# Opening four feed-forwards on two token halves in turn, with the activations standing still in TensorE

## The chip, the cores and the metric

The kernel runs on one core of a Trainium2 chip. The metric is the device time of one execution in microseconds (us). TensorE is PE in the profile, VectorE DVE, ScalarE ACT, GpSimd POOL, and SyncE, which here only issues the weight loads, SP.

## What is computed

A two-layer transformer over 256 tokens of width 1024, everything in float32. Before each feed-forward the residual stream is updated and normalized, then modulated by two vectors worked out from a conditioning input:

```
y   = (previous layer's output)            # [256, 1024]
X   = X + gate * rms_norm(y)               # f0, f1, f2; in f3 without the norm of y
h   = rms_norm(X) * (1 + scale) + shift    # per column of the width
out = (silu(h @ Wg) * (h @ Wu)) @ Wd       # Wg, Wu: [1024, 2816], Wd: [2816, 1024]
```

There are four feed-forwards, f0, f1, f2 and f3. Ahead of f0, f1 and f3 stands an output projection (abo, cdo, o2); ahead of f2 stands f1.

## The kernel before, in words

The five engines run programs written by hand, one function each (`pe`, `act`, `dve`, `pool`, `sp`), and meet at counting semaphores. Each engine executes its instructions in the order in which its function writes them; an instruction that waits holds all that stand behind it on that engine.

**Products in three parts.** A float32 operand is split into a high part (a copy to the type fp32r, made by ACT) and a low part (operand minus high part, made by DVE). A product is the sum of high·high, low·high and high·low. The split activations are HH and HLo, 8 slices of 128 (width) x 256 (tokens); the split hidden values are HDH and HDL.

**Weights.** A plan lists 255 chunks of 1 MB, weight chunks and modulation chunks, in the order of use. SP loads them in that order into five buffers (L2168), each when the chunk five places before has been used. A weight chunk is two halves (units) of 128 x 1024; for each, ACT writes the high part (`high`, L996) and DVE the low part (`low`, L1433) into one of six slots. A modulation chunk is used up by DVE in two products with the conditioning vector (`gemv`, L1423). Every engine walks the same plan (`Walk`), so weight splits and modulation products stand at fixed places of DVE's queue. `next_weights(tag, n)` brings the first n units of a feed-forward up to date.

**A feed-forward** (`ffn`, L567 on PE). For j = 0 to 21 PE multiplies two weight halves (128 columns of Wg, 128 of Wu) with all 256 tokens: 48 products in which a 128 x 128 piece of weight stands and 256 columns of activations move. ACT takes silu, DVE multiplies (L1621), ACT and DVE split the result (L1624), and two j later the down product (`rows`, L513) adds 12 products of 512 columns to four accumulation banks, two for each half of 128 tokens. In f3 (tag in WIDE) j from 1 on moves high and low activations in one product of 512 columns. j = 0 runs slice by slice (k), as the slices of activations come.

**An opening** (the part that is changed). The four banks hold y, banks 0 and 1 for tokens 0 to 127, 2 and 3 for 128 to 255. `add_normed` (L1082 on ACT, L1547 on DVE): ACT sums the squares of each bank, DVE multiplies it by the gate row (`gated_bank`, L1539), both work out the root (`first_root`, `row_root`), DVE updates X (`new_rows`, L1544), ACT sums the squares of X (`row_sums`). `add_gated` (L1569) is the form without the norm of y. `modulate` on PE (L541) turns the eight slices of X for both halves (L556) and spreads 1/root over the partitions by a product with a diagonal matrix (`spread`); then, slice by slice, DVE scales the turned slice (L1502), ACT adds the shift while it writes the high part (L1044), and DVE writes the low part (L1497). `busy_wide(n)` issues n products of 512 columns whose result nobody reads, between these steps.

Of the kernel before, what the change touches and what calls it, by code (L numbers as in the profile page):

```python
# [11 lines left out]
WIDE = ("f3",)  # L12
# [178 lines left out]
def build(nc, xT, small, vecs, ssm, consts, firsts, WS, scratch, gates_out, out):  # L191
    fp32 = mybir.dt.float32
# [14 lines left out]
    with ctx:  # L207
# [70 lines left out]

        def grow(tag):

            if tag in ("f0", "f1", "f3"):
                return FB[:, :]
            return SC[:, 7168:8192] if tag == "f2" else sqf[:, 0:1024]

        def junk(tag, qt):

            return sqf[:, 1024:2048] if qt == 0 else sqf[:, 0:1024] if tag in ("ab", "f0", "f1", "f3") else FB[:, :]
# [124 lines left out]
        def pe(e):  # L412
# [153 lines left out]

            def ffn(tag, slow, gcol):  # L567
                def down(j):
                    key = (tag, "dn", j // 2)
                    wt = weight(key, j % 2)  # L570
                    w.wait_ge(*D.at(("hdl", tag, j)))
                    rows(tag, (HDH, HDL), j % 3, wt, j == 0, j == 21, [("down", tag, j), used(key, j % 2)])

                for j in range(22):
                    key = (tag, "in", j)
                    wide = tag in WIDE and j > 0
                    pair = [take((key, g)) for g in range(2)] if wide else [take((key, 0))] * 2
                    wt = [[x.rearrange("p (k n) -> p k n", k=8) for x in weight(key, 0)]]
                    if j == 0:
                        wt.append([x.rearrange("p (k n) -> p k n", k=8) for x in weight(key, 1)])  # L580
                        turns = [(g, k) for k in range(8) for g in range(2)]
                    else:
                        turns = [(g, k) for g in range(2) for k in range(8)]
                    for g, k in turns:
# [225 lines left out]
            modulate("f0", 32, (6, 4, 5, 4))  # L810
# [71 lines left out]
            modulate("f1", 80, (6, 4, 5, 4))  # L882
# [25 lines left out]
            modulate("f2", 104, (6, 4, 5, 4))  # L908
# [70 lines left out]
            modulate("f3", 152, (2, 2, 4, 4))  # L979
            ffn("f3", lambda j: None, 160)  # L980

        def act(e):
# [65 lines left out]

            def parts(tag, k, src, n=2):
                fn(HH[:, k:k + n, :], src, F.Copy).then_inc(*A.up(*[("hh", tag, k + i) for i in range(n)]))  # L1050
# [56 lines left out]
            def ffn(tag, slow, gcol):  # L1107
                e.preload_act_table_set("silu_and_others")
                for j in range(22):
                    key = (tag, "in", j)  # L1110
                    high(walk.weight(key, 0))
                    if j == 0:
                        high(walk.weight(key, 1))
                    walk.done(key, 0)
                    if j > 0:
                        high(walk.weight(key, 1))
# [5 lines left out]
                    if j > 1:  # L1122
                        w.wait_ge(*D.at(("hf", tag, j - 2)))
                    if tag in WIDE and j > 0:
# [5 lines left out]
                        if j > 1:  # L1130
                            w.wait_ge(*D.at(("hdl", tag, j - 2)))
# [122 lines left out]
            add_normed("f0", "abo", True)  # L1254
            modulate("f0", 24, 32)
# [75 lines left out]
            add_normed("f1", "cdo", True)  # L1331
            modulate("f1", 72, 80)
# [8 lines left out]
            def lags(j):  # L1341
                if j == 0:
# [12 lines left out]
            add_normed("f2", "f1", False)  # L1355
            modulate("f2", 96, 104)
# [49 lines left out]
            roots("f3")  # L1406
            modulate("f3", 144, 152)
# [3 lines left out]
        def dve(e):  # L1411
# [99 lines left out]

            def gate(tag, gcol, f, g):
# [55 lines left out]

            def add_gated(tag, name):  # L1569
                for qt in range(2):  # L1570
# [7 lines left out]
                    if tag == "f3" and qt == 0:  # L1578
                        next_weights(tag, 3)
# [14 lines left out]
            def ffn(tag, later, steps, after, row):  # L1594
                for j in range(22):
                    key = (tag, "in", j)
                    low(walk.weight(key, 0))
                    if j == 0:
                        low(walk.weight(key, 1))
                    walk.done(key, 0)  # L1600
                    if j > 0:
                        low(walk.weight(key, 1))
# [4 lines left out]
                    for _ in range(steps):  # L1607
                        next(later, None)
                    if tag in WIDE and j > 0:
# [148 lines left out]
            add_normed("f0", "abo", 32, S("nw")[:, 16:24], True)  # L1758
            modulate("f0", 24)
# [138 lines left out]
            add_normed("f1", "cdo", 80, S("nw")[:, 48:56], True)  # L1898
            modulate("f1", 72)
# [44 lines left out]
            add_normed("f2", "f1", 104, S("f1n"), False)  # L1944
            modulate("f2", 96)
# [95 lines left out]
            factors("f3", 152, S("f2n"))  # L2041
            add_gated("f3", "o2")
            modulate("f3", 144)
# [310 lines left out]
```

## Time and profile before

| what | value |
|---|---|
| runs of the kernel before | 1229.58, 1230.48, 1235.21 us (median 1230.48) |
| the profiled execution | 1230.09 us; its span 1228.2 us, granted TensorE clock 0.984 |
| PE busy | 1144.4 us, 93% |
| DVE busy | 948.5 us, 77% |
| ACT busy | 602.0 us, 49% |
| chain that ended last | PE 72%, DVE 16%, ACT 6%, DMA 4% |

Busy time of PE counts each product to its modelled end, so it is no measure of how well PE is used; the timeline, which gives each instruction's start, length and the idle time before it, says more. The openings of f0, f1, f2 and f3 lie at about 179, 500, 705 and 1025 us of the span.

### The profile page before, as it was taken

Reading aid. Unit: us, or ns where it says so; the run is one execution under the profiler, and the core shown is the slowest. Engines: PE = TensorE matmul, PEld = TensorE weight load, DVE = VectorE, ACT = ScalarE, POOL = GpSimd, SP = SyncE. Lnnn points to the kernel's source line nnn. Section 1 sums busy time; section 2 is a strip of 40 time slices with the busy share of each in tenths; the row PEclk is TensorE's granted clock in tenths of the full one; section 3 lists DMA queues with packets and bytes.
Section 4 is the critical chain, followed back from the end, with each engine's and each line's share of the span. In section 5 each row is a group of like instructions: output and inputs, shape, how many; then the busy total and the mean of one; then the engine's idle time right before and its main releaser. Section 6 shows DMA issues by size and latency. Waiting matters only on the chain.

```text
span 1228.2 us, 19517 instructions
## 1 busy us (share of the span) xinstructions
PE 1144.4 (93%) x8036; PEld 1026.6 (84%) x8036; DVE 948.5 (77%) x1638; ACT 602.0 (49%) x1055; POOL 77.1 (6%) x110
## 2 busy tenths in 40 slices
PE   2697899999999998999999999999999979999996
PEld 1696579899997996898998989999989968888885
DVE  5997758888777965788888678897776868777655
ACT  2435755443456457644444664444453265555553
POOL 1020000000000000285000000000000000000000
PEclk9999899999999999999999999999999999999998
DMA  9994235788982951377899637889723542666731
GB/s 374 364 390 166 94 138 194 303 325 283 336 323 72 409 223 58 118 270 261 319 242 361 224 123 285 312 279 330 299 94 119 108 181 88 225 253 259 182 124 35
DMA packets 41097, 280.74 MB, mean 229 GB/s; under 512 B 4768, under 2 KB 5296, under 8 KB 8240
## 3 DMA queue, kind: packets, MB, share of 16 engines
q1 hardware_dynamic: 37584, 269.27, 60.1%
q0 software_dynamic: 2416, 7.92, 2.0%
q10 hardware_dynamic: 1008, 2.30, 0.5%
q8 instruction: 63, 1.03, 0.3%
q14 instruction: 26, 0.21, 0.1%
HBM read 277.85 MB, written 1.10 MB: 227 GB/s over the span
## 4 chain that ended last, share of the span: by engine, by line
PE 72%; DVE 16%; ACT 6%; DMA 4%; issue 1%; SPq 0%; DVEq 0%; ACTq 0%
PE PS L419 71%; DVE LO L1433 5%; DMA raw<-WS 4%; DVE raw L1423 3%; ACT HI L987 2%; ACT SC L987 1%; DVE TMP L1502 1%; DVE HB L1497 1%; ACT SQ L987 1%; PE PS L642 1%; DVE TMP L1539 1%; ACT HB L987 1%; DVE X L1544 1%; DVE TMP L1774 1%; ACT RS L987 0%
## 5 line engine op out<-in xcount | busy, mean ns | idle before, releaser
L419 PE MATMUL PS<-HB,HI 128*128 128x256 f32 (+1 forms) x3160 | 650.3, 299 | 26.1 <-ACT HB L987 18.4
L419 PEld LDWEIGHTS PS<-HB,HI 128*128 128x128 f32 x3160 | 512.0, 193 | 52.5 <-ACT HB L987 20.9
L419 PE MATMUL PS<-HB,LO 128*128 128x256 f32 x1748 | 495.6, 284 | 0.0
L1433 DVE TENSOR_TENSOR LO<-raw,HI 128x1024 fp32r<-128x1024 f32 x340 | 406.1, 1231 | 93.5 <-ACT HI L987 93.2
L987 ACT ACTIVATE HI<-raw 128x1024 fp32r<-128x1024 f32 x340 | 338.4, 1047 | 92.5 <-PE PS L419 48.4
L419 PEld LDWEIGHTS PS<-HB,LO 128*128 128x128 f32 x1748 | 336.5, 193 | 2.9
L1423 DVE CUSTOM_DVE_ANT_0 raw<-raw,CB,SM 128x1024 f32<-128x1024 f32 x168 | 211.5, 1293 | 15.9 <-DMA raw<-WS 15.9
L987 ACT ACTIVATE HDH<-FB 128x256 fp32r<-128x256 f32 x88 | 36.8, 418 | 233.1 <-DVE FB L1621 209.5
L419 PE MATMUL PS<-HI,HDH 128*128 128x512 f32 x352 | 140.2, 398 | 0.0
L419 PE MATMUL PS<-HI,HDL 128*128 128x512 f32 x352 | 139.4, 396 | 0.0
L419 PE MATMUL PS<-LO,HDH 128*128 128x512 f32 x352 | 139.1, 395 | 0.0
L419 PE MATMUL PS<-HI,HB 128*128 128x512 f32 (+2 forms) x352 | 90.3, 345 | 7.0 <-DVE HB L1522 5.8
L419 PEld LDWEIGHTS PS<-HI,HDL 128*128 128x128 f32 x352 | 66.4, 189 | 16.0
L419 PEld LDWEIGHTS PS<-HI,HDH 128*128 128x128 f32 x352 | 66.4, 189 | 13.5
L1624 DVE TENSOR_TENSOR HDL<-FB,HDH 128x256 fp32r<-128x256 f32 x88 | 37.8, 429 | 51.6 <-ACT HDH L987 51.6
L419 PEld LDWEIGHTS PS<-LO,HDH 128*128 128x128 f32 x352 | 66.4, 189 | 12.9
L419 PEld LDWEIGHTS PS<-HI,HB 128*128 128x128 f32 x352 | 61.3, 191 | 17.1 <-ACT HB L987 6.4
L987 ACT ACTIVATE FB<-PS 128x256 f32<-128x256 f32 (+1 forms) x115 | 45.3, 394 | 57.8 <-PE PS L419 57.5
L419 PE MATMUL PS<-LO,HB 128*128 128x512 f32 (+2 forms) x176 | 60.2, 342 | 0.0
L987 ACT ACTIVATE SC<-PS 128x512 f32<-128x512 f32 (+3 forms) x57 | 31.0, 566 | 59.2 <-PE PS L419 48.8
L2064 POOL DMA_DIRECT2D gates_out<-GV x7 | 6.5, 922 | 542.9 <-DVE GV L1517 281.9
L419 PE MATMUL PS<-SC 128*64 128x256 f32 (+4 forms) x336 | 35.0, 355 | 2.7 <-DVE SC L1672 1.9
(234 smaller groups left out, 919.9 us busy)
## 6 DMA issues: line engine op xcount, KB each, us to landing
raw<-WS SPq DMA_DIRECT2D x255, 1024.0 KB, 5.4
SC<-scratch POOLq DMA_DIRECT2D x2, 1024.0 KB, 16.3
FB<-gates_out POOLq DMA_DIRECT2D x3, 512.0 KB, 4.5
SQ<-gates_out POOLq DMA_DIRECT2D x3, 512.0 KB, 9.1
X<-xT ACTq DMA_DIRECT2D x1, 1024.0 KB, 6.7
SC<-ssm POOLq DMA_DIRECT2D x2, 512.0 KB, 3.8
out<-TMP SPq DMA_DIRECT2D x4, 256.0 KB, 2.6
CB<-vecs SPq DMA_DIRECT2D x1, 512.0 KB, 6.4
```

The lines of the kernel that those rows point to most:

```text
L419: return e.matmul(o, l, r, start=start, stop=stop, skip_group_check=True)
L642: x = e.transpose(ps[:, n * 128:(n + 1) * 128], s[:, n * 128:(n + 1) * 128], C("ident"))
L987: return e.activation(o, a, f, **k)
L1423: e.tensor_tensor_reduce(x, x, CB[:, :], 1.0, S("mb")[:, c:c + 1], O.mult, O.add, MV[:, c:c + 1]) \
L1433: e.tensor_tensor(LO[:, s % HL, :], raw_half(j, h), HI[:, s % HL, :].bitcast(fp32), O.subtract).then_inc(*D.up(("lo", s)))
L1497: e.scalar_tensor_tensor(HLo[:, k, :], TMP[:, k, :], MV[:, sh + k:sh + k + 1], HH[:, k, :].bitcast(fp32), O.add, O.subtract).then_inc(*D.u ...
L1502: e.scalar_tensor_tensor(TMP[:, k, :], turned(k), AV[:, k:k + 1], RS[:, 3, :], O.mult, O.mult) \
L1539: e.tensor_tensor(gy[b // 2][:, c], PS[:, b, :], grow(tag)[:, c], O.mult).then_inc(*D.up(("gy", tag, b)))
L1544: e.scalar_tensor_tensor(X[:, qt, c], gy[qt][:, c], r_n[:, qt:qt + 1], X[:, qt, c], O.mult, O.add) \
L1624: e.tensor_tensor(HDL[:, j % 3, :], HF[:, j % 2, :], HDH[:, j % 3, :].bitcast(fp32), O.subtract) \
L1774: e.tensor_tensor(o, a, b, f).then_inc(*D.up(*ev))
L2064: e.dma_start(bass.AP(gates_out.tensor, n * 1024, [[1, 128], [128, 8]]), GV[:, :], allow_slow_non_contiguous=True) \
```

## The change

In the four openings f0 to f3 (not in those of the other layers) the halves of the tokens go through the opening one behind the other, and j = 0 and j = 1 of the feed-forward become one head:

- The first two weight chunks of each feed-forward are laid out on the host so that unit n holds, for slices k = 2n and 2n+1 of the width, 512 columns: 256 of Wg and 256 of Wu.
- On DVE, X of one half is multiplied by its 1/root as rows (`scaled_rows`), into the buffer gy. PE turns these rows (`turn_half`); the product with the diagonal matrix falls away. DVE scales and shifts each turned slice of 128 columns in one instruction, ACT copies the high part, DVE subtracts (`half_parts`), in steps of 2, 2 and 4 slices.
- On PE (`head`) a half's activations stand still and 512 weight columns move: 8 slices x 3 products for each half. The second half's turning is issued ahead of k = 6 of the first half. The result has tokens on the partitions; after silu and multiplication, PE turns it back (`turn_hidden`, between the two weight halves of j = 2), and the loop goes on from j = 2.
- The order on ACT and DVE is that of `add_halves`. With `late` (f0, f1) the second half's banks come after the first half's parts.
- The fillers, the table load of ACT and some first steps of side work (`slow`, `later`) move with it.

```diff
+            def turn_half(tag, qt):
+                for h in range(2):
+                    w.wait_ge(*D.at(("xr", tag, qt, h)))
+                    for k in range(4 * h, 4 * h + 4):
+                        i = e.transpose(turned_half(qt, k), gy[qt][:, k * 128:k * 128 + 128], C("ident"))
+                    i.then_inc(*P.up(("turned", tag, qt, h)))
+            def head(tag, sc, fill):
+                mods(sc + 8)
+                busy_wide(fill[0])
+                turn_half(tag, 0)
+                busy_wide(fill[1], HDH)
+                for qt in range(2):
+                    ps = take(("head", tag, qt))
+                    for k in range(8):
+                        if qt == 0 and k == 6:
+                            turn_half(tag, 1)
+                        key, half = head_unit(tag, k)
+                        wt = [x[:, k % 2 * 512:k % 2 * 512 + 512] for x in weight(key, half)]
+                        a = [x[:, k, half_cols(qt)] for x in (HH, HLo)]
+                        w.wait_ge(*A.at(("hh", tag, qt, k)))
+                        mm(ps[:, :], a[0], wt[0], k == 0, False)
+                        mm(ps[:, :], a[0], wt[1], False, False)
+                        w.wait_ge(*D.at(("hlo", tag, qt, k)))
+                        i = mm(ps[:, :], a[1], wt[0], False, k == 7)
...
@@ ffn on PE
-                for j in range(22):
+                for j in range(2, 22):
...
+                            if j == 2:
+                                turn_hidden(tag)
@@ the calls on PE
-            modulate("f0", 32, (6, 4, 5, 4))
+            head("f0", 32, (2, 0))
-            modulate("f1", 80, (6, 4, 5, 4))
+            head("f1", 80, (2, 2))
-            modulate("f2", 104, (6, 4, 5, 4))
+            head("f2", 104, (10, 4))
-            modulate("f3", 152, (2, 2, 4, 4))
+            head("f3", 152, (4, 4))
@@ ACT
+            def half_parts(tag, qt):
+                t3 = junk(tag, qt).rearrange("p (k n) -> p k n", k=8)
+                for n, m in half_steps:
+                    w.wait_ge(*D.at(("t", tag, qt, m - 1)))
+                    fn(HH[:, n:m, half_cols(qt)], t3[:, n:m, :], F.Copy) \
...
+            def add_halves(tag, name, normed, late):
...
+                squares_of(0, 1)
+                output_root(0)
+                if late:
+                    next_weights(tag, 1)
+                else:
+                    squares_of(2)
+                row_sums(tag, 0)
+                first_root(tag, 0, x_)
+                if late:
+                    next_weights(tag, 3)
+                else:
+                    squares_of(3)
+                    output_root(1)
+                half_parts(tag, 0)
+                next_weights(tag, 4)
+                if late:
+                    squares_of(2, 3)
+                    output_root(1)
+                row_sums(tag, 1)
+                first_root(tag, 1, x_)
+                e.preload_act_table_set("silu_and_others")
+                half_parts(tag, 1)
@@ DVE
+            def scaled_rows(tag, qt):
+                for h in range(2):
+                    c = slice(h * 512, h * 512 + 512)
+                    w.wait_ge(*D.at(("x", tag, qt, h)))
+                    e.tensor_scalar(gy[qt][:, c], X[:, qt, c], r_n[:, qt:qt + 1], -0.5, O.mult, O.mult) \
+                        .then_inc(*D.up(("xr", tag, qt, h)))
+            def half_parts(tag, qt, sh):
...
+                for i, (n, m) in enumerate(half_steps):
+                    for k in range(n, m):
+                        w.wait_ge(*P.at(("turned", tag, qt, k // 4)))
+                        e.tensor_scalar(t3[:, k, :], turned_half(qt, k), AV[:, k:k + 1], MV[:, sh + k:sh + k + 1],
+                                        O.mult, O.add).then_inc(*D.up(("t", tag, qt, k)))
+                    if i:
+                        lows(*half_steps[i - 1])
+                lows(*half_steps[-1])
+            def add_halves(tag, name, sh, sc, gain, normed, late):
...
+                factors(tag, sc, gain)
+                gated_rows(0)
+                gated_rows(1)
+                updated(0)
+                if late:
+                    next_weights(tag, 1)
+                else:
+                    gated_rows(2)
+                normed_rows(0)
+                if late:
+                    next_weights(tag, 2)
+                else:
+                    gated_rows(3)
+                half_parts(tag, 0, sh)
+                next_weights(tag, 4)
+                if late:
+                    gated_rows(2)
+                    gated_rows(3)
+                updated(1)
+                normed_rows(1)
+                half_parts(tag, 1, sh)
@@ ffn on DVE, ahead of the loop from j = 2
+                for n, (key, half) in enumerate(first_halves[tag]):
+                    use(key, half)
+                    if n % 2:
+                        qt = n // 2
+                        w.wait_ge(*A.at(("silh", tag, qt)))
+                        e.tensor_tensor(HF[:, qt, :], SIL[:, qt, :], bank(("head", tag, qt))[:, 256:512], O.mult) \
+                            .then_inc(*D.up(("hfh", tag, qt), ("free", ("head", tag, qt))))
```

## Rows read from the trace of the kernel before

**Rows 1.** The page's first part: busy us, share of the span, instructions.

```profile
PE 1144.4 (93%) x8036; PEld 1026.6 (84%) x8036; DVE 948.5 (77%) x1638; ACT 602.0 (49%) x1055; POOL 77.1 (6%) x110
```

**Rows 2.** Timeline of PE at f0, f1, f2, f3: start, us, instruction, [idle before].

```profile
178.82 1.52 PE L419 MATMUL PS<-HB 128*128 128x512 f32 x6
...
187.63 0.39 PE L419 MATMUL PS<-HB,HI 128*128 128x256 f32 x1 [1.50 <-ACT HB L987]
...
206.84 0.39 PE L419 MATMUL PS<-HI,HDH 128*128 128x512 f32 x1
...
500.36 1.52 PE L419 MATMUL PS<-HB 128*128 128x512 f32 x6
...
509.27 0.36 PE L419 MATMUL PS<-HB,HI 128*128 128x256 f32 x1 [0.67 <-ACT HB L987]
...
527.23 0.39 PE L419 MATMUL PS<-HI,HDH 128*128 128x512 f32 x1
...
705.02 1.55 PE L419 MATMUL PS<-HB 128*128 128x512 f32 x6
706.82 1.09 PE L556 MATMUL PS<-CN,X 128*128 128x128 f32 x8 [0.25 <-DVE TMP L1539]
...
713.40 0.35 PE L419 MATMUL PS<-HB,HI 128*128 128x256 f32 x1 [0.67 <-ACT HB L987]
...
731.36 0.39 PE L419 MATMUL PS<-HI,HDH 128*128 128x512 f32 x1
...
1024.90 0.61 PE L419 MATMUL PS<-HB 128*128 128x512 f32 x2
...
1031.54 0.36 PE L419 MATMUL PS<-HB,HI 128*128 128x256 f32 x1 [0.67 <-ACT HB L987]
...
1044.02 0.49 PE L419 MATMUL PS<-HB,HI 128*128 128x512 f32 x1 [0.21 <-DVE FB L1621]
```

**Rows 3.** PE's pitch: timeline of the projection ahead of f0; window of f2.

```profile
171.79 0.62 PE L419 MATMUL PS<-HI,HB 128*128 128x512 f32 x2
...
177.91 0.62 PE L419 MATMUL PS<-HI,HB 128*128 128x512 f32 x2
...
720.00:725.50 5.50, 5.50 (x48) 1.00 0.68 204
```

**Rows 4.** Timeline: PE's stalls in f0, f1; window: length, busy, clock, DMA.

```profile
229.30 0.39 PE L419 MATMUL PS<-HB,HI 128*128 128x256 f32 x1 [2.39 <-DVE LO L1433]
...
567.30 0.36 PE L419 MATMUL PS<-HB,HI 128*128 128x256 f32 x1 [1.67 <-DVE LO L1433]
...
230.40:233.70 3.30, 3.30 (x17) 0.50 1.01 425
```

**Rows 5.** Groups by form, DVE and ACT: busy us, mean ns of one.

```profile
L1433 DVE TENSOR_TENSOR LO<-raw,HI 128x1024 fp32r<-128x1024 f32 x340 | 406.1, 1231 | 93.5 <-ACT HI L987 93.2
...
L1423 DVE CUSTOM_DVE_ANT_0 raw<-raw,CB,SM 128x1024 f32<-128x1024 f32 x168 | 211.5, 1293 | 15.9 <-DMA raw<-WS 15.9
...
L1544 DVE SCALAR_TENSOR_TENSOR X<-TMP,NR,X 128x512 f32<-128x512 f32 x16 | 11.3, 749 | 0.3
...
L1658 DVE TENSOR_SCALAR SC<-SC 128x256 f32<-128x256 f32 x16 | 4.9, 348 | 0.1
...
L1989 DVE TENSOR_SCALAR TMP<-PS,SM 128x256 f32<-128x256 f32 x4 | 1.9, 479 | 0.1
...
L1522 DVE TENSOR_TENSOR HB<-TMP,HB 128x512 fp32r<-128x512 f32 x2 | 1.4, 692 | 1.4 <-ACT HB L987 1.4
...
L987 ACT ACTIVATE HB<-TMP 128x512 fp32r<-128x512 f32 x2 | 1.3, 630 | 2.6 <-DVE TMP L2023 2.6
```

**Rows 6.** Timeline of DVE in f2's opening, updates of X and the root.

```profile
703.21 1.42 DVE L1544 SCALAR_TENSOR_TENSOR X<-TMP,NR,X 128x512 f32<-128x512 f32 x2
...
707.43 1.42 DVE L1544 SCALAR_TENSOR_TENSOR X<-TMP,NR,X 128x512 f32<-128x512 f32 x2
...
710.47 0.27 DVE L1470 TENSOR_SCALAR NR<-NR 128x1 f32<-128x1 f32 x1 [0.40 <-ACT NR L987]
```

More of the change, by code:

```diff
@@ L565, in modulate, with turn_hidden @@
                     busy_wide(fill[3], HDH)
+            def turn_half(tag, qt):
[22 more added lines that the diff above has]
+                        i = mm(ps[:, :], a[1], wt[0], False, k == 7)
+                        if qt and k % 2:
+                            i.then_inc(*P.up(used(key, half), *([("head", tag, 1)] if k == 7 else [])))
+                    if not qt:
+                        i.then_inc(*P.up(("head", tag, 0)))
+                for qt in range(2):
+                    banks.give(("head", tag, qt))
+            def turn_hidden(tag):
+                ps = take(("hturn", tag))
+                for qt in range(2):
+                    w.wait_ge(*D.at(("hfh", tag, qt)))
+                    for n in range(2):
+                        i = e.transpose(ps[:, n * 256 + qt * 128:n * 256 + qt * 128 + 128],
+                                        HF[:, qt, n * 128:n * 128 + 128], C("ident"))
+                i.then_inc(*P.up(("hturn", tag)))
+                banks.give(("hturn", tag))
             def ffn(tag, slow, gcol):
@@ L1107, in ffn @@
             def ffn(tag, slow, gcol):
-                e.preload_act_table_set("silu_and_others")
-                for j in range(22):
+                for n, (key, half) in enumerate(first_halves[tag]):
+                    use(key, half)
+                    if n % 2:
+                        qt = n // 2
+                        w.wait_ge(*P.at(("head", tag, qt)))
+                        fn(SIL[:, qt, :], bank(("head", tag, qt))[:, 0:256], F.Silu).then_inc(*A.up(("silh", tag, qt)))
+                for j in range(2, 22):
                     key = (tag, "in", j)
                     high(walk.weight(key, 0))
-                    if j == 0:
-                        high(walk.weight(key, 1))
                     walk.done(key, 0)
-                    if j > 0:
-                        high(walk.weight(key, 1))
+                    high(walk.weight(key, 1))
                     walk.done(key, 1)
@@ L1567, in add_normed, with gated_rows, updated, normed_rows @@
                 spread(tag, 1)
+            def add_halves(tag, name, sh, sc, gain, normed, late):
+                def gated_rows(b):
+                    gated_bank(tag, name, b, normed)
+                    if normed:
+                        mean(tag + "y", b // 2, h_, (b % 2,))
+                def updated(qt):
+                    if normed:
+                        row_root(tag + "y", qt)
+                        new_rows(tag, qt)
+                    else:
+                        for h in range(2):
+                            c = slice(h * 512, h * 512 + 512)
+                            w.wait_ge(*D.at(("gy", tag, 2 * qt + h)))
+                            e.tensor_tensor(X[:, qt, c], X[:, qt, c], gy[qt][:, c], O.add).then_inc(*D.up(("x", tag, qt, h)))
+                def normed_rows(qt):
+                    mean(tag, qt, x_)
+                    row_root(tag, qt)
+                    scaled_rows(tag, qt)
+                factors(tag, sc, gain)
[9 more added lines that the diff above has]
+                    next_weights(tag, 2)
+                else:
+                    gated_rows(3)
[7 more added lines that the diff above has]
+                half_parts(tag, 1, sh)
             def add_gated(tag, name):
@@ L1594, in ffn @@
             def ffn(tag, later, steps, after, row):
-                for j in range(22):
+                for n, (key, half) in enumerate(first_halves[tag]):
+                    use(key, half)
+                    if n % 2:
+                        qt = n // 2
+                        w.wait_ge(*A.at(("silh", tag, qt)))
+                        e.tensor_tensor(HF[:, qt, :], SIL[:, qt, :], bank(("head", tag, qt))[:, 256:512], O.mult) \
+                            .then_inc(*D.up(("hfh", tag, qt), ("free", ("head", tag, qt))))
+                for j in range(2, 22):
                     key = (tag, "in", j)
                     low(walk.weight(key, 0))
-                    if j == 0:
-                        low(walk.weight(key, 1))
                     walk.done(key, 0)
-                    if j > 0:
-                        low(walk.weight(key, 1))
+                    low(walk.weight(key, 1))
                     walk.done(key, 1)
@@ L1606, in ffn @@
                         mods(row[0] + 8)
-                    for _ in range(steps):
+                    if j == 2:
+                        w.wait_ge(*A.at(("hdh", tag, 1)))
+                        e.tensor_tensor(HDL[:, 0:2, :], bank(("hturn", tag)).rearrange("p (j n) -> p j n", j=2),
+                                        HDH[:, 0:2, :].bitcast(fp32), O.subtract) \
+                            .then_inc(*D.up(("hdl", tag, 0), ("hdl", tag, 1), ("free", ("hturn", tag))))
+                    for _ in range(2 * steps if j < 4 else steps):
                         next(later, None)
-                    if tag in WIDE and j > 0:
+                    if tag in WIDE:
                         for g, o in enumerate((SIL[:, j % 2, :], HF[:, j % 2, :])):
@@ L2299 @@
             g, u, _ = ff[key[0]]
[L2300 to L2301 removed]
+            if key[2] < 2:
+                a = fm(np.concatenate([g[:, 0:256], u[:, 0:256]], 1)[key[2] * 512:key[2] * 512 + 512])
+            else:
+                c = slice(key[2] * 128, key[2] * 128 + 128)
+                a = tiles(np.concatenate([g[:, c], u[:, c]], 1))
         else:
```

79 lines of the change are left out of this document (44 added, 35 removed).

## Prediction

> **What bounds the kernel now.** I read the page first: TensorE (PE) is busy for 93% of the span [rows 1], so time is won only where PE waits or runs at half its clock, or where a queue that it follows (VectorE, DVE) is shortened. The change touches four places, where a token update ends and a feed-forward opens; so I next read PE's timeline there [rows 2]. In each group of three rows the first is the filler behind the last product of the layer before, the second the feed-forward's first product, the third the first product behind it that marks a known place (the first down product, which follows j=2; in the last group the start of j=2). The waits between layers are 8.81, 8.91, 8.38 and 6.64 us, filled with filler products and transposes. Two pitches turn the marks into the end of j=1: products of 512 columns come each 0.2267 us (27 between the two rows of the token update), those of 256 columns each 0.12 us (48 touch a window of 5.5 us, two of them only at its edges) [rows 3]; 48 of these are one j, 5.76 us. So j=0 and j=1 end at 201.08, 521.47, 725.60 and 1043.8.
>
> What follows an opening differs. In f0 and f1 PE later stands 2.39 and 1.67 us for a low weight half from DVE [rows 4]: there DVE is the bound, and PE time won ahead of that stall is waited away again. In f2 and f3 the only such entry is 0.21 us [rows 2]: PE is the bound, and what the opening wins or loses shows in full.
>
> **The change, part by part.** I call T the moment when DVE can begin on the first token half's turned rows, T1 the same for the second half.
>
> *Products.* 96 products of 256 columns (11.5 us) become 48 of 512 (10.9 us) [rows 3]; the 0.6 us is inside the sums below. If the new ones ran at a slower pitch, 0.01 us each would cost 0.5 us an opening.
>
> *DVE's work on one half.* Eight scale-and-shift steps of 128 columns out of PSUM, and three subtractions (256, 256, 512 columns). No row has the 128-column step. Bounds: the 256-column form out of PSUM takes 479 ns, the same operation out of SBUF 348 ns [rows 5]. An instruction that follows at once starts some 0.08 before the record of the last one ends (two updates of X of 749 ns take 1.42 us [rows 5, 6]); so 0.40 is the upper pitch, and half of 0.27, 0.13, the lower. I take 0.26 (the PSUM row less 128 columns), 2.1 us. The subtractions are one of 692 ns and two half as wide, some 0.43 each by estimate; ScalarE's copies (two narrow ones and one of 630 ns [rows 5]) alternate with them. Step by step: the first PE product can run at T+1.14, the last low part is there at T+4.1, DVE is free at T+4.0.
>
> *The first half (f2).* The update of X ends at 704.63 [rows 6]. From the end of such an update to the row root, DVE needs 1.62 us in the trace (708.85 to 710.47 [rows 6]), of which about 0.2 went to the other half's instructions: 1.4. The root takes 0.5 and the two scaled 512-column copies 0.88 (from 348 ns for 256), then comes one gating multiply: DVE is free at 708.1. PE has ten fillers (2.3 us) from 705.02 and four transposes (0.62, from eight in 1.09 [rows 2]): T=708.15, first product 709.3 instead of 713.40. By the same steps T is 179.95 and 501.5 in f0 and f1 (PE bounds: fillers 0.45, transposes), and 1027.1 in f3, where DVE's queue holds the multiply of bank 2 ahead of the first half's root and so waits for a product that ends 1.36 us before 1024.90.
>
> *The second half.* Here the change puts a wait: PE's queue holds the transposes of the second half ahead of k=6, and all 24 products of that half stand behind them. They wait for DVE, whose queue runs in this order: the first half's parts (T+4.0), the weight halves not yet split (one in f2, with a short wait for ScalarE: T+5.5; two of 1231 ns [rows 5] in the others: T+6.3), in f0 and f1 two gating multiplies (T+7.6), root and update of X (f2 T+7.4; f3 two additions, T+7.6; f0, f1 T+9.6), 1.4 to the root, 0.5, and 0.48 for the first scaled copy. PE may start the transposes at T+9.85 (f2), T+10.05 (f3) and T+12.05 (f0, f1); its first-half products k=0 to 5 are done at T+5.3 (f2) or T+6.65 (where the third weight half is late). So a **new gap** of 4.55, 3.4 and 5.4 us opens. Behind it stand eight transposes (0.94), k=6 and 7 (1.36, which cover the scale-and-shift of the second half) and 24 products (5.44): the head ends at T+17.6, T+17.8 and T+19.8. The transposes of the hidden values add 0.5.
>
> *Sum on PE at full clock*, against the ends of j=1 above: f2 726.25, 0.65 later; f3 1045.4, 1.5 later; f1 521.8, 0.3 later. f0 ends at 199.75, but its j=2 then waits: the gated product of the second half stands in DVE's queue behind the end of its parts (T1+4.1=196.8), four low weight halves (4.6), four modulation products of 1293 ns (4.8 with overlap [rows 5]) and the first gated product (0.4), about 207.0, while PE asks at 202.6. So j=2 ends at 210.4 and j=5 can start at 230.35, without the stall that held it to 229.30; that stall had also put the clock down for 3.3 us [rows 4], 1.65 us lost, so f0 comes out 0.6 ahead. In f1, DVE leaves its opening 1.65 us later, but is spared two round trips with ScalarE (the pairs of gated product and split for j=0 and 1), some 3.7 us: its stall of 1.67 us goes, and f1 is 1.4 ahead. Together: 0.15 us later, no change.
>
> *The clock.* Behind the stall of 2.39 us the granted clock was 0.50 for 3.3 us; behind that of 1.67 us it stayed up [rows 4]. The new gaps are longer than both. Each may cost 0 to 1.65 us; I take the middle, 0.95, because part of the low stretch can fall into the gap itself. That makes f0 0.35, f2 1.6 and f3 2.45 later, f1 0.4 ahead: **4.0 us more**. The Trainium skill (TensorE: Matmul & The Clock Gate, section "Why this matters for your kernels") advises against leaving gaps between bursts of matmuls, as they put the clock back to its lower level. By that rule all four gaps fall and the sum is the slower rival's; by the row of 1.67 us alone, it is 0.15. The trace agrees with it for 2.39 us.
>
> *What I cost at nothing.* The second table load of ScalarE moves ahead of the second half's copies, where ScalarE waits for DVE; if that cover went, 1.3 us an opening. GpSimd's loads and tables that wait for the updated X or the last low part of f1 start some 3 to 6 us later; DVE's first use of them stands behind the opening's splits, and without that cover f1 would lose what they are late. The weight loads on SP's queue follow the splits, which come earlier than before; no opening waits for them. The turned layout of the first two weight chunks is made on the host.
>
> The profiled execution took 1230.09 us, its span 1228.2; the median of the runs is 1230.48, 0.4 above. So 1230.48+4.0 gives 1234.5.
>
> **The rivals.**
> *The second half is hidden* (faster). If the scaled rows of the second half are ready at about T+5.3, PE runs through: each head ends 12.3 us behind its first product, at 721.6 in f2 (4.0 sooner) and 1040.6 in f3 (3.3 sooner). In f0 and f1 it would be 7.7 and 6.5, but DVE's bound takes most of it back; I leave 2 each. Sum 11.3 less: 1219. For it: PE begins 3.3 to 6.5 us sooner everywhere. Against: eight serial steps of DVE and ScalarE, all with rows, stand between.
> *The clock falls in each new gap* (slower). Place: ahead of the second transposes, four times. At 1.65 each, f0 is 1.05, f1 0.3, f2 2.3 and f3 3.15 later: 6.8, 1237.3; and if the low stretch lasts as long again in two of them, 3.3 more, 1240.6. It decides from a gap of about 2.4 us on. For it: the row of 2.39; against: part of the low stretch can pass in the gap.
> *The change does nothing* (the openings only swap one wait for another, with the clock up): 1230.6; it lies inside the forecast's case.
>
> **How the numbers follow.** A measurement of this kernel can tell about 0.5% (6.15 us) from no change. The forecast's case, 1230 to 1236.5, gets 0.45; the hidden half, 1219 to 1224, 0.23; the fallen clock, 1236.7 to 1241, 0.32. These are the chances of the same, faster and slower. Ends: the scale-and-shift at 0.13 instead of 0.26 would take 1 us out of every half, two an opening, which leads from the forecast towards 1226; at 0.40 it adds 1 us a half. The range 1221 to 1241 takes in these and leaves out the far part of the first rival.
>
> **What would show it.** Right: PE's first head product some 1.1 us behind its first transposes; a gap of 3 to 5.5 us on PE ahead of the second transposes, ended by DVE's scaled copy; a clock of 0.50 behind some of these gaps; heads that end within 2 us of the old j=1; in f0 a wait in j=2 for the gated product; the stalls for low weight halves gone. Wrong: a gap under 1.5 us there (then the first rival), a scale-and-shift far from 0.26, or DVE stalls in f1 that stay.

## The result, and the profile after

The changed kernel takes 1239.62 us (median of six runs, 1237.14 to 1244.29) against 1231.42 for the kernel before on the same chips: a ratio of 1.0062, 95% interval 1.0046 to 1.0078. By that ratio it is 7.6 us slower, where the forecast was 4.0 and the slower rival 6.8. A second series of it, run later, gave 1.0055 (1.0041 to 1.0070).

The page's first part, of after (it answers to [rows 1]):

```profile
PE 1137.7 (92%) x7823; PEld 1011.0 (82%) x7823; DVE 955.2 (77%) x1664; ACT 596.4 (48%) x1033; POOL 81.6 (7%) x110
```

PE is busy 6.7 us less than before, and the span of this execution is 7.8 us longer (1236.0): PE waits 14.5 us more. (Products at the low clock count as busy, so what the clock costs is not in that figure.) PE's timeline at the four openings shows where; columns as in [rows 2]. In each group the first row is the filler behind the layer before, the row of L583 the second half's transposes, the row of L617 the transposes of the hidden values inside j=2, the last the first down product.

```profile
180.58 0.62 PE L431 MATMUL PS<-HB 128*128 128x512 f32 x2
...
194.06 1.97 PE L583 MATMUL PS<-CN,TMP 128*128 128x128 f32 x8 [5.16 <-DVE TMP L1613]
...
209.68 0.44 PE L617 MATMUL PS<-CN,FB 128*128 128x128 f32 x2 [2.49 <-DVE FB L1765]
...
213.75 0.50 PE L431 MATMUL PS<-HI,HDH 128*128 128x512 f32 x1 [0.78 <-DVE HDL L1778]
...
502.92 0.62 PE L431 MATMUL PS<-HB 128*128 128x512 f32 x2
...
516.41 1.97 PE L583 MATMUL PS<-CN,TMP 128*128 128x128 f32 x8 [5.17 <-DVE TMP L1613]
...
528.44 0.60 PE L617 MATMUL PS<-CN,FB 128*128 128x128 f32 x4
...
707.46 2.46 PE L431 MATMUL PS<-HB 128*128 128x512 f32 x10
...
711.64 0.50 PE L431 MATMUL PS<-HI,HB 128*128 128x512 f32 x1
...
720.62 1.92 PE L583 MATMUL PS<-CN,TMP 128*128 128x128 f32 x8 [4.29 <-DVE TMP L1613]
...
732.88 0.60 PE L617 MATMUL PS<-CN,FB 128*128 128x128 f32 x4
...
736.51 0.50 PE L431 MATMUL PS<-HI,HDH 128*128 128x512 f32 x1 [0.15 <-DVE HDL L1778]
...
1030.43 1.07 PE L431 MATMUL PS<-HB 128*128 128x512 f32 x4
...
1042.89 1.09 PE L583 MATMUL PS<-CN,TMP 128*128 128x128 f32 x8 [3.10 <-DVE TMP L1613]
...
1053.52 0.60 PE L617 MATMUL PS<-CN,FB 128*128 128x128 f32 x4
1057.57 0.50 PE L431 MATMUL PS<-HI,HDH 128*128 128x512 f32 x1 [0.64 <-DVE HDL L1778]
```

Three things are to be seen. A gap of 3.10 to 5.17 us stands ahead of every second half, ended by VectorE's scaled copy. Eight transposes take 1.09 us behind the gap of f3 and 1.92 to 1.97 behind the other three. And the first down product waits for the low part of the hidden values, a wait that the kernel before did not have. The windows of after right behind the four gaps give the clock (columns: stretch, its length, busy us of PE, weight loads, DVE, ACT and POOL, granted clock, DMA share, GB/s; of the two levels of the clock that the rows show, 1.00 is the higher and 0.50 the lower):

```profile
191.90:198.50 6.60, 4.43 (x15) 3.86 (x16) 4.85 (x16) 3.40 (x8) 0.00 (x0) 0.50 0.09 37
516.10:519.40 3.30, 2.99 (x11) 2.76 (x12) 2.48 (x8) 1.36 (x3) 0.00 (x0) 0.51 0.35 129
720.90:724.20 3.30, 3.30 (x13) 2.91 (x12) 2.54 (x9) 0.83 (x2) 0.00 (x0) 0.51 0.02 5
1043.00:1046.40 3.40, 3.40 (x20) 2.92 (x21) 3.04 (x10) 0.95 (x3) 0.00 (x0) 1.00 0.54 200
```

In f1 and f2 the low stretch lies almost wholly on work, not in the gap: in f2 all of its 3.30 us are busy, at half speed. In f0 it begins 2.16 us before the transposes (191.90 against 194.06), so a third of it falls into the gap; but it is twice as long, and 4.43 us of it are work.

To compare kernels I take two marks from each trace, the filler's start and the first down product, and two lengths: an opening (filler to first down product) and a stage (filler to the next opening's filler, in f3 to the span's end). Before, f3's first down product is this row of PE's timeline:

```profile
1049.68 0.40 PE L419 MATMUL PS<-HI,HDH 128*128 128x512 f32 x1
```

| us | f0 | f1 | f2 | f3 | f0 stage | f1 stage | f2 stage | f3 stage |
|---|---|---|---|---|---|---|---|---|
| before | 28.02 | 26.87 | 26.34 | 24.78 | 321.54 | 204.66 | 319.88 | 203.35 |
| before_again | 28.04 | 26.89 | 26.37 | 24.90 | 321.60 | 204.32 | 320.12 | 203.30 |
| after | 33.17 | 28.82 | 29.05 | 27.14 | 322.34 | 204.54 | 322.97 | 205.59 |
| after_again | 33.76 | 28.96 | 29.01 | 27.90 | 323.10 | 204.97 | 324.75 | 206.33 |
| fill_gaps | 34.24 | 28.24 | 27.83 | 27.15 | 322.70 | 203.64 | 322.33 | 205.74 |
| hidden_copy_first | 32.26 | 28.94 | 28.98 | 27.71 | 322.22 | 206.95 | 323.31 | 206.15 |
| only_f0_f1 | 33.76 | 28.91 | 26.35 | 24.91 | 323.14 | 207.04 | 320.69 | 203.31 |
| rows_first_f2_f3 | 33.19 | 30.23 | 26.71 | 25.39 | 322.28 | 207.04 | 322.05 | 203.97 |
| rows_first | 31.55 | 25.87 | 26.22 | 25.38 | 321.51 | 201.67 | 321.90 | 203.96 |
| rows_first_filled2 | 30.27 | 25.89 | 26.22 | 25.38 | 321.80 | 204.28 | 320.26 | 203.98 |
| rows_first_filled2_copy | 29.34 | 25.14 | 25.57 | 24.61 | 319.25 | 201.52 | 321.16 | 203.10 |

f0's opening is 5 us longer and its stage less than 2 us: most of it comes back. In f2 and f3 nothing does. (A stage also holds what the clock does late in it: f2's in after_again has 6.8 us at the low clock around a wait of 3.91 us that stands ahead of f3 in every kernel, in the first profile of after 3.4 us.)

### The profile page after: what moved, and what is told of

Read it like the earlier page. It is cut to its first block, busy times and chain, and to the rows that moved or that the text cites. A ratio compares the mean times of both kernels' runs of the same rounds, so it can differ in the third digit from the quotient of the medians.

```text
span 1236.0 us, 19083 instructions
## 1 busy us (share of the span) xinstructions
PE 1137.7 (92%) x7823; PEld 1011.0 (82%) x7823; DVE 955.2 (77%) x1664; ACT 596.4 (48%) x1033; POOL 81.6 (7%) x110
## 4 chain that ended last, share of the span: by engine, by line
PE 76%; DVE 13%; ACT 6%; DMA 4%; issue 1%; SPq 0%; DVEq 0%; ACTq 0%
PE PS L431 74%; DMA raw<-WS 4%; DVE LO L1530 4%; DVE raw L1520 2%; ACT SC L1039 2%; ACT HI L1039 1%; DVE SQ L1629 1%; ACT SQ L1039 1%; DVE TMP L1662 1%; DVE HB L1594 1%; DVE TMP L1599 1%; PE PS L694 1%; PE PS L583 1%; ACT HB L1039 1%; ACT RS L1039 1%
## 5 line engine op out<-in xcount | busy, mean ns | idle before, releaser
L431 PE MATMUL PS<-HB,HI 128*128 128x256 f32 (+1 forms) x2920 | 599.6, 298 | 19.2 <-ACT HB L1039 15.1
L431 PEld LDWEIGHTS PS<-HB,HI 128*128 128x128 f32 x2920 | 472.2, 192 | 42.0 <-ACT HB L1039 16.2
L431 PE MATMUL PS<-HB,LO 128*128 128x256 f32 x1620 | 458.0, 283 | 0.0
L431 PEld LDWEIGHTS PS<-HB,LO 128*128 128x128 f32 x1620 | 310.5, 192 | 3.1
L431 PE MATMUL PS<-HI,HB 128*128 128x512 f32 (+2 forms) x480 | 135.9, 366 | 11.2 <-DVE HB L1645 5.8
L1039 ACT ACTIVATE HDH<-FB 128x256 fp32r<-128x256 f32 x80 | 33.5, 418 | 177.9 <-DVE FB L1795 155.2
L431 PEld LDWEIGHTS PS<-HI,HB 128*128 128x128 f32 x480 | 86.2, 194 | 31.5 <-ACT HB L1039 9.1
L431 PE MATMUL PS<-LO,HB 128*128 128x512 f32 (+2 forms) x240 | 86.3, 360 | 0.0
L1798 DVE TENSOR_TENSOR HDL<-FB,HDH 128x256 fp32r<-128x256 f32 x80 | 34.1, 426 | 48.0 <-ACT HDH L1039 48.0
L431 PEld LDWEIGHTS PS<-LO,HB 128*128 128x128 f32 x240 | 46.6, 194 | 6.1
```

The costliest lines, as they stand in the source:

```text
L431: return e.matmul(o, l, r, start=start, stop=stop, skip_group_check=True)
L1039: return e.activation(o, a, f, **k)
L1798: e.tensor_tensor(HDL[:, j % 3, :], HF[:, j % 2, :], HDH[:, j % 3, :].bitcast(fp32), O.subtract) \
```

## The experiments

**Is it chance? before_again, after_again.** Both kernels unchanged, for second profiles; after_again was also timed.

> The kernel before, unchanged, for a second profile: in the two profiles shown the out-projection ahead of f0, which the change does not touch, ends 1.76 us later with the change. If that is chance (the clock and the transfers of the stages ahead), this profile's time of that filler lies anywhere within 2 us of 178.8, with another count of low clock stretches ahead of it; if the change caused it, it is within 0.3 us of 178.82.

> The changed kernel, unchanged, beside the next one, and for a second profile. Theory A: ratio 1.006 again; openings from filler to first down product within 0.3 us of 33.17, 28.82 and 29.05 in f0, f1, f2 where the low clock lies as in the first profile; f3 27.1 if its gap of 3.1 us leaves the clock up, 28.8 or more if the clock falls there; the later wait in f1 for a low weight half, whose transfer sets it, anywhere from 0.6 to 2.2 us.

Measured: the filler ahead of f0 starts at 180.56 in before_again, against 178.82 [rows 2]. So the 1.76 us by which the change seemed late ahead of f0 is chance, and 6.0 of the 7.8 us of the two spans belong to the openings. The lengths of the openings of before repeat within 0.12 us. after_again: ratio 1.0055; f1 and f2 repeat within 0.2 us, f0 is 0.6 longer, and in f3 the clock fell this time:

```profile
1046.93 1.87 PE L583 MATMUL PS<-CN,TMP 128*128 128x128 f32 x8 [3.11 <-DVE TMP L1613]
...
1059.11 0.60 PE L617 MATMUL PS<-CN,FB 128*128 128x128 f32 x4
```

From these transposes to those of the hidden values it is 12.18 us, against 10.63 in the first profile: 1.55 us for the same work behind the same gap. The opening is 0.76 us longer (27.90, where 28.8 or more was expected), not 1.55, since the wait for the hidden values' low part is then covered.

**What does the clock cost? fill_gaps.**

```
 if qt == 0 and k == 6:
+    busy_wide({"f0": 20, "f1": 20, "f2": 16, "f3": 11}[tag])
     turn_half(tag, 1)
```

> Fillers (20, 20, 16 and 11 products of 512 columns at 0.2267 us each) stand in the new gap of f0, f1, f2 and f3, ahead of the second half's transposes; nothing else changes. Theory A (the clock that falls behind a gap costs 1.7 us in f1 and f2 and 2.2 in f0, where VectorE takes it back at the hidden transposes; nothing in f3): the clock stays at 1.00 behind the gaps, heads of f1 and f2 end 1.7 us sooner behind their first transposes, f0's first down product comes no sooner, in all 3.4 us less than the changed kernel, a ratio of 1.0035 to the kernel before. Rival B (only the length of the chain on VectorE and ScalarE counts, the low clock lies in time that is waited away anyway): within 0.6 us of the changed kernel, ratio 1.006. Rival D (fillers delay the transposes or take PSUM from what follows): slower than the changed kernel.

Measured: 1.0037 (1.0022 to 1.0052), 3.1 us under the change by the two ratios, whose intervals overlap a little. PE's timeline in f2, the wait in f0, then the window behind f2's gap:

```profile
718.47 1.09 PE L583 MATMUL PS<-CN,TMP 128*128 128x128 f32 x8 [0.67 <-DVE TMP L1614]
...
729.16 0.60 PE L618 MATMUL PS<-CN,FB 128*128 128x128 f32 x4
...
733.14 0.50 PE L431 MATMUL PS<-HI,HDH 128*128 128x512 f32 x1 [0.52 <-DVE HDL L1779]
...
207.61 0.69 PE L618 MATMUL PS<-CN,FB 128*128 128x128 f32 x2 [3.12 <-DVE FB L1766]
```

```profile
718.50:722.00 3.50, 3.50 (x20) 3.02 (x21) 3.14 (x10) 1.02 (x3) 0.00 (x0) 1.00 0.00 0
```

The clock stays up. From the second transposes to those of the hidden values f2 takes 10.69 us instead of 12.26: 1.57 us was the clock's share. The first down product gains only 1.22, as its wait grows from 0.15 to 0.52. By the same rows f1 takes 10.69 us instead of 12.03, and f3, whose clock had stayed up in the first profile, is as long as there. In f0 the head ends 1.1 us sooner behind the filler, and the wait for the second gated product grows from 2.49 to 3.12 us, as theory A had it; its low stretch moved behind that wait, so f0's opening even became longer. Rivals B and D fall, B by f2's rows more than by the times: the clock costs 1.3 to 1.6 us in an opening that TensorE bounds, and by the ratios about two fifths of the whole loss, a share that is only roughly known. The next run is about the rest, the length of the gap.

**What does the gap cost? rows_first.** Both halves' tokens are updated ahead of the first half's parts, and the second half's scaled rows follow close behind those. VectorE (ScalarE alike):

```
 normed_rows(0)
 if late:
     next_weights(tag, 2)
-else:
-    gated_rows(3)
-half_parts(tag, 0, sh)
-next_weights(tag, 4)
-if late:
     gated_rows(2)
-    gated_rows(3)
+gated_rows(3)
 updated(1)
-normed_rows(1)
+half_parts(tag, 0, sh, lambda: mean(tag, 1, x_))
+if tag != "f2":
+    next_weights(tag, 3)
+normed_rows(1, True)
+next_weights(tag, 4)
 half_parts(tag, 1, sh)
```

> VectorE and ScalarE update both halves' tokens before the first half's parts; the second half's scaled rows follow directly behind the first half's parts (behind the third weight half in f0, f1, f3). Theory A (the gap ahead of the second transposes and the clock behind it are the whole loss): first products come 1.3 to 2.9 us later, the gaps shrink below 1 us, the clock stays up, heads end sooner than in the changed kernel by 4.5 us in f2, 2.2 in f3, about 4 in f1, and in f0 about 3 at the first down product; in all 9 to 13 us less, a ratio between 0.995 and 0.999 to the kernel before. Rival C (what follows an opening is bound by VectorE everywhere, so a head that ends sooner only waits longer at the hidden transposes or at a low weight half): within 2 us of the changed kernel. Rival E (the later first half costs as much as the gap did): ratio about 1.006.

Measured: 0.9975 (0.9961 to 0.9989), 10.7 us under the change by the ratios and 3.1 under the kernel before. PE's timeline in f2:

```profile
701.61 2.45 PE L431 MATMUL PS<-HB 128*128 128x512 f32 x10
...
708.17 0.50 PE L431 MATMUL PS<-HI,HB 128*128 128x512 f32 x1 [2.16 <-ACT HB L1039]
...
712.74 1.04 PE L583 MATMUL PS<-CN,TMP 128*128 128x128 f32 x8
...
723.87 0.60 PE L617 MATMUL PS<-CN,FB 128*128 128x128 f32 x4
```

The first product comes 6.56 us behind the filler, 2.4 later than with the change; the second transposes wait for nothing, and the hidden values are turned 22.26 us behind the filler instead of 25.42. Rivals C and E fall. But two parts of theory A did not come out: the heads of f1, f2 and f3 end 3.7, 3.2 and 1.8 us sooner and f0's first down product comes 1.6 sooner, where about 4, 4.5, 2.2 and 3 were expected; and in f0 and f1 the gap did not go but moved ahead of the first product, where the clock fell again. The timeline in f0 and f1, then the windows behind the two waits for the first product:

```profile
183.34 0.79 PE L431 MATMUL PS<-HI,HB 128*128 128x512 f32 x1 [3.42 <-ACT HB L1039]
...
205.35 0.44 PE L617 MATMUL PS<-CN,FB 128*128 128x128 f32 x2 [3.12 <-DVE FB L1765]
...
504.96 0.50 PE L431 MATMUL PS<-HI,HB 128*128 128x512 f32 x1 [3.05 <-ACT HB L1039]
```

```profile
183.40:189.00 5.60, 5.60 (x13) 4.39 (x14) 5.28 (x15) 4.93 (x10) 0.00 (x0) 0.50 0.01 3
506.50:509.50 3.00, 3.00 (x8) 2.04 (x8) 2.76 (x7) 2.76 (x6) 0.00 (x0) 0.51 0.20 72
```

In f0 the wait for the second gated product is 3.12 us: there VectorE is the bound.

**Which openings lose? only_f0_f1 and rows_first_f2_f3.** The first gives f2 and f3 back all that the kernel before had, the weight layout included; the second has the order of rows_first in f2 and f3 alone. The first's edit puts the old `modulate`, the old loop from j = 0 and the old orders of ScalarE and VectorE back for f2 and f3; the second's is that of rows_first, made to hang on the layer.

> f0 and f1 open in the new way, f2 and f3 as in the kernel before (their first two weight chunks in the old layout too). Theory A (in f0 and f1 VectorE's later stall, which the change takes away, pays for the longer opening; in f2 and f3, bound by TensorE, nothing does): f0 to f1 0.8 us more than before, f1 to f2 0.1 less, the rest as before; in all 0.7 us more, a ratio of 1.0006, between 0.999 and 1.002. Rival (each of the four openings carries a like share of the 7.7 us): ratio 1.003 to 1.004.

> The order of rows_first in f2 and f3 alone; f0 and f1 as in the change. Theory A (f2 and f3 hold the loss): f2 opens 2.8 us sooner and f3 1.8 sooner than in the changed kernel, all of it seen at the end, ratio 1.002 to 1.003, 4.6 us under the changed kernel of the same chip. Rival (f0 and f1 carry half of the loss, 3.9 us): ratio 1.003 to 1.004 at the least, and then rows_first would have won as much in f0 and f1 as here.

Measured: 1.0017 (0.9998 to 1.0035) and 1.0021 (1.0010 to 1.0033), the latter beside after_again's 1.0055. Both are in theory A's range; the first interval alone does not shut its rival out, the second nearly does. So f0 and f1 carry some 2 us of the loss (0 to 4 by the intervals) and f2 and f3 the greater part, some 5 to 6. But the last clause of the rival came true: rows_first won as much again in f0 and f1 (from 1.0021 to 0.9975, in two series). What an opening lost is not what it can win: in rows_first f1's stage went 3 us below the kernel before.

In only_f0_f1 f1's stage is 207.04 us instead of 204.5, with an opening that is no longer. The rows say why: first PE in only_f0_f1 and the window behind it, then PE and ScalarE at the same place of after.

```profile
660.94 0.36 PE L431 MATMUL PS<-HB,HI 128*128 128x256 f32 x1 [1.98 <-DVE LO L1625]
```

```profile
661.60:664.60 3.00, 3.00 (x16) 3.00 (x15) 2.49 (x4) 0.34 (x2) 0.00 (x0) 0.50 1.07 391
```

```profile
658.12 0.36 PE L431 MATMUL PS<-HB,HI 128*128 128x256 f32 x1 [1.08 <-DVE LO L1530]
```

```profile
648.39 1.06 ACT L1039 ACTIVATE HI<-raw 128x1024 fp32r<-128x1024 f32 x1 [2.76 <-DMA raw<-WS]
```

Late in f1 PE waits once more for a low weight half, and there the chain begins at a transfer (DMA share 1.0). In the two profiles of before that wait is 0.90 and 0.56 us; in those with the new f1 it is 0.7 to 2.2. In the three of nine profiles where it was 1.91, 1.98 and 2.17 the clock fell behind it, and these stages are some 2.5 us longer than those with the same opening and a shorter wait (in rows_first_f2_f3 f1 is as long for another reason: its opening had a low stretch twice as long). The stall of 1.67 us [rows 4] is gone in all nine. That the transfers set the later wait is read from these rows; no run changed them, and what made it longer in one profile than in another is not shown.

**The wait for the hidden values: hidden_copy_first.** In j=2, on both engines, copy and subtraction go ahead of the weight half that is split out of turn:

```
+if j == 2:
+    ...
 low(walk.catch_up(walk.unit - 1, 1))
 if j == 12:
     mods(row[0] + 8)
-if j == 2:
-    ...
```

> In j=2 the copy and the subtraction of the turned hidden values go ahead of the weight half that is split out of turn. Theory A (the first down product waits 0.78, 0.15 and 0.64 us in f0, f2 and f3 for the low part of the hidden values, since VectorE and ScalarE split a weight half first): these waits fall below 0.1 us, f3's first down product comes 0.6 us sooner behind the fillers, f2's 0.15; 1.0 to 1.5 us of the whole, less than one look can tell. Rival: the waits stay, since the chain transposes, copy, subtraction is itself longer than the 24 products of j=2 behind it.

Measured (a single time, 1239.93 us): the waits are gone in all openings. PE's timeline in f3, and later in f1:

```profile
1056.42 0.60 PE L617 MATMUL PS<-CN,FB 128*128 128x128 f32 x4
...
1059.68 0.39 PE L431 MATMUL PS<-HI,HDH 128*128 128x512 f32 x1
```

```profile
657.83 0.36 PE L431 MATMUL PS<-HB,HI 128*128 128x256 f32 x1 [1.91 <-DVE LO L1530]
```

3.26 us between the two instead of 4.05 (0.8 sooner; 0.6 was expected); but f3's opening as a whole is 0.57 longer, as its clock fell behind a gap of 3.11 us, and f1 had its later wait of 1.91. One time cannot show the gain.

**Together: rows_first_filled2 and rows_first_filled2_copy.** Fillers between the first transposes and the first product, in all four openings (the calls of f1 and f2 are shown); then the edit of hidden_copy_first as well.

```
...
-head("f1", 80, (2, 2))
+head("f1", 80, (2, 13))
...
-head("f2", 104, (10, 4))
+head("f2", 104, (10, 12))
...
```

> As rows_first, and the wait between the first half's transposes and its first product is filled (26 narrow products of zeros in f0, 13, 12 and 8 products of 512 columns in f1, f2, f3 instead of 2, 4 and 4). Theory A (the clock falls behind a gap of 3.05 us or more there, in f0 and f1, and only f1 shows it): f1's first down product 1.7 us sooner behind the filler than in rows_first (25.87), f2 and f3 within 0.3 of it, f0's first down product no sooner since it waits for VectorE; in all 1.7 us less, a ratio of 0.996. Rival: f1's low clock moves to its next gap, and nothing is won: 0.9975.

> As rows_first_filled2, and the copy and the subtraction of the turned hidden values go ahead of the weight half split out of turn. Theory A (0.5 to 0.6 us of the first down product in f1, f2 and f3 is that wait): waits for the hidden values' low part below 0.1 us, 1.1 us less in f2 and f3 together, f1's 0.56 won only if the later wait for a low weight half does not grow by as much; ratio 0.995. Rival (the weight half split later is missed later): waits for low weight halves in f1 grow from 1.1 to 1.9 us as in the look with the copy first alone, and the ratio is that of rows_first_filled2 or above.

Measured: 0.9961 (0.9940 to 0.9981) and 0.9949 (0.9927 to 0.9971). The fillers are a miss: f1's opening is 25.89 us, as without them (25.87). With the clock up PE comes sooner to a weight half that is not split yet, and a wait of 1.00 us stands where the slow products had been; only f0 opens 1.3 us sooner, and its stage does not show it. The rival's mechanism is there too: late in f1 the wait came to 2.17 us, the clock fell behind it, and f1's stage is 2.6 us longer than in rows_first. The copy's edit takes 0.65 to 0.93 us from every opening (last two lines of the table), and here the wait late in f1 came out at 1.55 with the clock up. The two ratios overlap, so that its gain is shown by the rows, not by the time. The last version is 0.5% faster than the kernel before.

## Why the prediction was 3.6 us too low: the low clock cost more

The time fell into the range, but not into the forecast's own case (1230 to 1236.5); what happened is nearest the slower rival, "the clock falls in each new gap", at 6.8 us more against 7.6 measured. That its number is so near is in part luck: in the first profile the clock stayed up in f3, and waits that no sum had took its place. Step by step:

- **The first half: right.** The first head product was forecast 2.27, 2.28, 4.28 and 3.34 us behind the filler (T+1.14 less the filler's start); it came at 2.33, 2.32, 4.18 and 3.38.
- **The scale-and-shift: too low.** In VectorE's timeline of after, f2:

```profile
710.41 1.36 DVE L1629 TENSOR_SCALAR SQ<-PS,AV,MV 128x128 f32<-128x128 f32 x4
```

  Less the 0.08 us by which records overlap, four take 1.28 us, 0.32 each, not 0.26: 0.5 us a half, inside the bounds. Taking the columns off in proportion was the error. A row of the kernel before, which the forecast overlooked, has 128 columns of such an operation out of SBUF:

```profile
L1483 DVE TENSOR_SCALAR RS<-CN,NR 128x128 f32<-128x128 f32 x14 | 4.0, 287 | 0.5
```

  Against 348 ns for 256 columns [rows 5], half the columns save 61 ns; the PSUM row less these and the overlap, 479 - 61 - 80 ns, would have given an estimate of 0.34 us.
- **The gap: right, in place, cause and size.** Forecast 5.4, 5.4, 4.55 and 3.4 us, measured 5.16, 5.17, 4.29 and 3.10. In f2 the second transposes began 10.21 us behind VectorE's first scale-and-shift, 0.36 later than forecast, and the products ahead of the gap ended later by a little more.
- **The head at full clock: right within 0.4.** The trace of fill_gaps turns f2's hidden values 23.85 us behind the filler; less the 24 products of j=2 ahead of them (2.88) and with the transposes (0.48) the head ends 0.87 later than the old j=1, forecast 0.65. f3, from the first profile of after (8 products of each width ahead, 2.8), comes to 1.9 where 1.5 was forecast. The scale-and-shift's pitch, 0.5 us a half, is more than what is missing.
- **The clock: the step that failed.** It was taken at 0.95 us a gap (the middle of its 0 to 1.65 would be 0.83), on the ground that part of the low stretch would fall into the gap. The runs give 1.57 (f2), 1.34 (f1) and, in f3, 0 in one profile and 1.55 in another. In f1 and f2 the low stretch lies behind the gap; in f0 a third of it does fall into the gap, as the forecast had it, but it was twice as long, and filling the gap let the head end 1.1 us sooner. In f2 this is 0.6 of the 1.1 us that the forecast missed; the head and the wait of the next point are most of the rest. The rule of the Trainium skill (TensorE: Matmul & The Clock Gate, section "Why this matters for your kernels") against gaps between bursts of matmuls would have the clock fall in all four. The trace agrees with it in f0, f1 and f2, behind gaps of 4.29 to 5.17 us; in f3, behind 3.10 and 3.11, it does in one profile of the changed kernel and not in the other.
- **The hidden values' transposes: half costed.** Their 0.5 us was in the sum, the chain behind them was not: copy and subtraction stand behind weight halves on both engines, and the first down product waits 0.78, 0.15 and 0.64 us in f0, f2 and f3. f3's stage, 2.2 us longer in the first profile where 2.45 was forecast, is right by luck: the clock cost nothing there, and the head (0.4 more) and this wait made up for it.
- **f0: right in kind.** The gated product of the second half held j=2 (a wait of 2.49 us), and the later stall of 2.39 us went, with the low clock behind it. PE went on 29.1 us behind the filler; the forecast's 207.0 for that product is 28.2 behind it, and the terms given for it add up to 206.6. Forecast 0.35 us more for the stage, measured 0.8 and 1.5. The forecast did not see that the opening before already had a low stretch, behind the first product's wait of 1.50 us (shown in the last section).
- **f1: right at the stall, wrong at what comes next.** The stall of 1.67 us went, as said. But the opening came out 2.0 to 2.1 us longer (0.4 of it from the clock's higher price), more than the 1.67 us that the stall gave back; and later in the same layer stands a wait for a low weight half, behind a transfer, which the forecast left out and which grew from 0.56 and 0.90 us to 1.08 and 1.37. 0.4 us ahead was forecast, and the stage came out between 0.1 ahead and 0.6 late, and 2.3 to 2.7 late in the two other kernels with the same opening where the clock fell behind that wait (hidden_copy_first, only_f0_f1).

The sum by stages, from the two profiles of each kernel, is 0.8 to 1.5 (f0), 0.1 less to 0.6 more (f1), 2.7 (f2, by its opening, since its stage also holds the low stretches ahead of f3) and 2.2 to 3.0 (f3): 5.6 to 7.8. The rival of the hidden second half fell, with gaps of 3.1 us and more. rows_first shows what it would have taken: the update of the second half ahead of the first half's parts.

## What to carry to other kernels

Splitting a stage into two halves paid here only when the second half's serial chain (root, update, root, scale) was done while the first half was worked on: put its slow steps ahead of the first half's bulk work on the same queue, even where that starts the first half later. Cost every new gap on TensorE as its length plus the low clock behind it at full price (here 1.3 to 1.6 us where it fell and TensorE was the bound), unless it is filled with products. Time won ahead of a stall is worth only what the next stall leaves; look for that one too, transfers included.

## What I had not expected of the hardware

Behind which wait the clock falls is not ordered by its length alone. It stayed up behind the stall of 1.67 us [rows 4] and fell in the same execution behind f0's first product [rows 2], ahead of which stand waits of 0.80 and 1.50 us; it stayed up behind f3's gap of 3.10 in one execution of the changed kernel and fell behind 3.11 in the next, with the same instructions around it. At the second hidden transposes of f0 the order is even turned round: the clock stayed up behind 2.49 us in after and fell behind 2.04 in after_again, and at 3.12 us it fell in rows_first and fill_gaps and stayed up in rows_first_filled2 and rows_first_filled2_copy. The windows behind f0's first product (before), the 2.49 (after) and the 2.04 (after_again):

```profile
189.60:192.70 3.10, 3.10 (x16) 3.10 (x16) 3.10 (x9) 1.98 (x5) 0.00 (x0) 0.50 0.00 0
```

```profile
209.70:213.00 3.30, 3.28 (x26) 3.07 (x26) 3.30 (x3) 0.60 (x1) 0.00 (x0) 1.00 0.98 400
```

```profile
210.80:214.20 3.40, 3.40 (x16) 3.40 (x17) 3.40 (x5) 0.60 (x1) 0.00 (x0) 0.50 1.03 388
```

So no limit for a harmless wait can be read from these runs, and the rival's "from a gap of about 2.4 us on" does not hold in them. A step of 128 columns out of PSUM has a record of 403 ns on VectorE, one of 256 columns 479 ns [rows 5]: cut fine, its work grows.
